# Moving the key-by-value product of the mLSTM sample heads from VectorE to GpSimd

### Which function is being tuned?

```python
# q, k, v: (8, 1, 4, 128); C: (8, 4, 128, 128); w_c, w_s: one factor per sample and head
C_new = w_c * C + w_s * einsum('bhe,bhd->bhed', v, k)      # outer product of value and key
n_new = w_c * n + w_s * k
num   = einsum('bhed,bhd->bhe', C_new, q)
h     = num / max(abs(sum(n_new * q)), exp(-m_new))
```

### What was edited?

GpSimd multiplies the copied keys of a head by the scaled values in place, right after it has issued what comes before in its order: for heads 0 and 1 behind the load of `rec_b` and the store of the normaliser, for heads 2 and 3 behind the load of their state. VectorE no longer does this multiply; before it adds `kb` to the state it waits for `outer_made`.

```diff
+    outer_made = sem("outer_made")
-    ds = Steps(sem("mlstm_decode"), scaled=2, add=1, cq=1, num=1, h=1)
+    ds = Steps(sem("mlstm_decode"), scaled=1, add=1, cq=1, num=1, h=1)
@@ GpSimd
+            def outer_product(h):
+                pool.wait_ge(kb_in[h % 2], 16 * ((H * l + h) // 2 + 1))
+                nc.gpsimd.tensor_tensor(kb[:, h % 2], kb[:, h % 2],
+                                        vs8[:, h].unsqueeze(2).to_broadcast([P, NS_TOK, P]),
+                                        ALU.mult).then_inc(outer_made, 1)
             pool.wait_ge(sn.sem, sn.after("drec", l))
             pool.dma_start(den_rows[l, 0].rearrange("(b h) -> b h", h=H), den8[:, 2]).then_inc(den_stored, 16)
             pool.wait_ge(den_stored, 16 * (l + 1))
             pool.dma_start(rec_b[:].rearrange("p b h -> p (b h)"),
                            den_rows[l].to_broadcast([P, NS_TOK * H])).then_inc(rec_in, 16)
             pool.dma_start(n_s[l], n_s0[:]).then_inc(st_ns, 16)
+            outer_product(0)
+            outer_product(1)
             for h in range(H):
...
                     pool.dma_start(Cs[:, h % 2], ml_C0[l, h + 2]).then_inc(C_in[h % 2], 16)
+                    outer_product(h + 2)
@@ VectorE, mlstm_decode
                 inc(by_token(C_h, w3b[:, h, NS_TOK:2 * NS_TOK]))
-                dve.wait_ge(kb_in[b], 16 * (rep // 2 + 1))
-                inc(by_token(kb[:, b], vs8[:, h]))
                 fill(2)
                 at("scaled")
+                dve.wait_ge(outer_made, rep + 1)
                 inc(tt_op(C_h, C_h, kb[:, b], ALU.add))
```

### What did one profiled run look like?

One profiled execution on the slowest core, in us unless ns is written; L12 is line 12 of the kernel. 1 busy time (PEld: TensorE's weight loads), 2 busy tenths in 40 slices (PEclk: granted clock), 3 DMA queues, 4 the chain that ended last, 5 costly groups with the idle time before them and its releaser, 6 DMA issues.

```text
span 2182.8 us, 38536 instructions
## 1 busy us (share of the span) xinstructions
PE 2073.6 (95%) x15443; PEld 1945.9 (89%) x15443; DVE 1335.9 (61%) x1964; ACT 847.2 (39%) x1175; POOL 209.2 (10%) x344
## 2 busy tenths in 40 slices
PE   7999999999999999999999999995999999999994
PEld 7998889999999999999988899994888888888873
DVE  5554457665555542345543666655788787888876
ACT  4311222543433222234122225433455555555644
POOL 0002231010000000000022310102000000000011
PEclk9999999999999999999999999997999999999996
DMA  4232238557222232222422384633677777787775
GB/s 177 81 116 84 91 103 283 171 180 282 93 89 96 87 97 93 92 88 79 119 86 79 128 278 151 189 99 120 214 241 243 239 249 247 225 262 238 241 263 165
DMA packets 108637, 352.37 MB, mean 161 GB/s; under 512 B 14168, under 2 KB 18328, under 8 KB 108248
## 3 DMA queue, kind: packets, MB, share of 16 engines
q1 hardware_dynamic: 87464, 278.46, 39.6%
q0 software_dynamic: 21056, 72.21, 10.0%
HBM read 304.80 MB, written 46.27 MB: 161 GB/s over the span
## 4 chain that ended last, share of the span: by engine, by line
PE 66%; DVE 14%; issue 7%; DMA 6%; ACT 6%; POOL 1%; ACTq 0%; SPq 0%; DVEq 0%; POOLq 0%
PE ps L1847 52%; PE ps L1841 7%; DVE w_lo L1135 6%; ACT w_hi L761 4%; DMA raw<-slabs 4%; PE ps L2151 3%; DVE gsum L1726 1%; PE ps L2153 1%; DVE usum L1737 1%; PE ps L2165 1%; DVE ma_parts L1767 1%; PE ps L2171 1%; DVE den L1365 1%; DVE yt L1762 0%; DMA mlstm_reciprocals<-den 0%
## 5 line engine op out<-in xcount | busy, mean ns | idle before, releaser
L1135 DVE TENSOR_TENSOR w_lo<-raw,w_hi 128x1024 fp32r<-128x1024 f32 x487 | 601.2, 1235 | 306.0 <-ACT w_hi L761 303.7
L761 ACT ACTIVATE w_hi<-raw 128x1024 fp32r<-128x1024 f32 x488 | 508.9, 1051 | 440.9 <-PE ps L1847 393.4
L1847 PE MATMUL ps<-h_hi,w_hi 128*128 128x260 f32 x2544 | 526.8, 288 | 21.7 <-DVE h_lo L1144 13.6
L1847 PE MATMUL ps<-h_hi,w_lo 128*128 128x260 f32 x2544 | 514.6, 284 | 0.0
L1847 PE MATMUL ps<-h_lo,w_hi 128*128 128x260 f32 x2544 | 513.9, 284 | 0.0
L1847 PEld LDWEIGHTS ps<-h_hi,w_hi 128*128 128x128 f32 x2544 | 396.9, 190 | 36.7 <-DVE w_lo L1135 22.0
L1847 PEld LDWEIGHTS ps<-h_hi,w_lo 128*128 128x128 f32 x2544 | 394.4, 189 | 0.0
L1847 PEld LDWEIGHTS ps<-h_lo,w_hi 128*128 128x128 f32 x2544 | 394.2, 190 | 0.0
L2151 PE MATMUL ps<-hg,w_hi 128*128 128x320 f32 x1408 | 375.3, 349 | 16.2 <-DVE w_lo L1135 12.9
L2153 PE MATMUL ps<-hg,w_lo 128*128 128x160 f32 x1408 | 334.8, 238 | 0.0
L2151 PEld LDWEIGHTS ps<-hg,w_hi 128*128 128x128 f32 x1408 | 266.2, 189 | 36.1 <-DVE w_lo L1135 24.0
(11 more groups left out here) (362 smaller groups left out, 2595.0 us busy)
## 6 DMA issues: line engine op xcount, KB each, us to landing
raw<-slabs SPq DMA_DIRECT2D x489, 512.0 KB, 4.2
gates_kept<-sq SPq DMA_DIRECT2D x64, 260.0 KB, 2.2
gs<-gates_kept POOLq DMA_DIRECT2D x64, 260.0 KB, 3.6
token_slots<-zeros POOLq DMA_DIRECT2D x1, 9600.0 KB, 34.7
rows_in<-token_slots POOLq DMA_DIRECT2D x9, 512.0 KB, 4.4
Cs<-ml_C POOLq DMA_DIRECT2D x8, 512.0 KB, 6.8
kb<-mlstm_key_query_rows POOLq DMA_DIRECT2D x8, 512.0 KB, 6.7
qb<-mlstm_key_query_rows POOLq DMA_DIRECT2D x8, 512.0 KB, 8.2
```

The lines of the kernel that those rows point to most:

```text
L761: nc.scalar.activation(w_hi[:, n % SPL], raw[:, place(n)], ACT.Copy).then_inc(hi_ready, 1)
L1135: tt_op(w_lo[:, n % SPL], raw[:, place(n)], w_hi[:, n % SPL].bitcast(F32), ALU.subtract).then_inc(lo_ready, 1)
L1847: ins = mm(out[:, hf], wgt_part[:, slot, tile], in_part[:, kk, HALF * hf:HALF * (hf + 1)], start=first and not ends and in_part is in_hi, ...
```

### What were the times without the change?

| what | before |
|---|---|
| median of 3 runs | 2181.29 us (2179.46 to 2182.74) |
| the profiled execution | 2184.47 us, span 2182.8 us, granted TensorE clock 0.981 |
| PE busy | 2073.6 us, 95% |
| DVE (VectorE) busy | 1335.9 us, 61% |
| ACT (ScalarE) busy | 847.2 us, 39% |
| POOL (GpSimd) busy | 209.2 us, 10% |
| chain that ended last | PE 66%, DVE 14%, issue 7%, DMA 6%, ACT 6%, POOL 1% |

### Did it help?

The kernel now needs 0.81% more time.

The changed kernel takes 2197.77 us (median of 4 runs, 2195.13 to 2200.46) against 2180.38 us of the kernel before: a ratio of 1.0081, 95% interval 1.0062 to 1.0099. It is slower by 17 us.

What follows compares the result with a forecast made beforehand. The prediction took TensorE to bound the kernel and pace the sample heads. Waits of 4.6 + 5.3 us less 2 us credit gave 8 us on 2181.3, rounded up for contention to 2190 us, range 2183 to 2196.

Steps and rivals of the forecast that it cites:

- TensorE's filler slabs pace the sample heads, so what VectorE sheds is worth little: Sample heads: two filler weight slabs per head, 6.2 us each, outlast VectorE's own work; eight multiplies, 9.8 us, mostly uncredited.
- The first product waits for the round trip; TensorE pauses for it and the gap reaches the end: Head 0: GpSimd's first product follows the reciprocals' round trip; TensorE waits 4.6 us in layer 0, 5.3 in layer 1.
- 9.9 - 2: Both layers: 9.9 us of TensorE waiting for the eviction, less 2 us credited for multiplies taken off VectorE.
- 3 x 1.22 + 0.69 us behind the product: Head 0, VectorE: add, query product, next split, then the eviction freeing an output bank; 4.4 us after the product.
- The rounding up for contention: Whole kernel: 2181.3 + 8 us rounded up to 2190 us for contention between the engines.
- The credit of 1 us per layer: Sample heads: gain from taking the multiplies off VectorE while TensorE sets the pace, 1 us per layer.
- Not slower if VectorE paces heads 1 to 3 and the eight multiplies come back: Heads 1 to 3: 9.8 us back against 9.9 us of waiting, giving 2181 us; chance of same time 0.16.

### Why the direction was right and the size was not

The main cause of the loss: head 0's product stands in GpSimd's order behind the round trip of the reciprocals, so VectorE waits 8.1 us (layer 0) and 8.7 us (layer 1) before an add. Behind that add stands the eviction TensorE needs, and TensorE pauses 8.0 and 8.5 us. Moving the products of heads 0 and 1 ahead of the wait for that round trip, and nothing else, brought the time back to 2184.46 us, a ratio of 1.0003 to the kernel before. The wait by itself, with every product made by VectorE again, gave 2190.05 us, 7 us above the kernel before. The rest came in the same place: the product's own 1.9 us per layer, and the stretched add and the slower restarts below; their shares are read from traces.

- "TensorE's filler slabs pace the sample heads, so what VectorE sheds is worth little": right. Through heads 1 to 3 of layer 0 TensorE finished a slab every 5.77 us without a pause before the change, and no faster with heads 1 to 3 alone on GpSimd, where the ratio is 0.9998 (0.9987 to 1.0009) though VectorE made six multiplies of 1.2 us fewer. Some of what VectorE shed came back in that run as stretch (a split took 2.92 us in place of 1.22), so it does not show TensorE's pace as the only reason.
- "The first product waits for the round trip; TensorE pauses for it and the gap reaches the end": right, and shown by both halves: head 0 alone on GpSimd lost 0.55%, heads 1 to 3 alone nothing.
- The size failed, in the steps that price TensorE's pause and its restart: 8 us were forecast, rounded up to a time of 2190 us, but the sample-head stages of the two layers (from the issue of the reciprocals' store to that of the last state store) grew by 16.9 us in sum, and 2197.77 us lies outside the range of 2183 to 2196. The waits of TensorE for the eviction grew from 4.0 to 17.3 us, by 13.3, where 9.9 - 2 had been forecast. Three terms were off:
  - The step "3 x 1.22 + 0.69 us behind the product" took the add at its price before. The second product follows the first at once and runs beside that add, which took 2.84 and 2.83 us in place of 1.22: 3.2 us. With head 0 alone on GpSimd it took 1.22 us, and the stages were 2.8 us shorter, though that run also took the products of heads 2 and 3 off GpSimd. The rounding up for contention was less than 1 us. The Trainium skill, page "SBUF — State Buffer", section "Who interferes with whom", says that a VectorE instruction with two inputs in SBUF contends with a GpSimd instruction that reads SBUF, and that whichever holds the shared pair blocks the other; the trace agrees (2.84 us against 1.22).
  - The credit of 1 us per layer did not arrive. Without the multiply the first eviction did come earlier, and the pauses before the first slab shrank from 2.07 and 1.66 us to none and 0.80. But that slab then ended earlier and waited longer for the same late eviction: 2 us.
  - TensorE's clock was left out, a cost put at nothing. After the pauses it was granted at half, in both layers. From its restart to the next refill of a weight buffer the slab took 8.56 and 8.29 us, where a restart at the full clock took 6.06 (the kernel with the wait and no product): 4.7 us. The kernel before paid 7.84 - 6.06 = 1.8 us of that in layer 0 of its profile and nothing in layer 1, so 2.9 us are new.
- The sum: 7.9 forecast + 3.2 + 2 + 2.9 = 16.0 of the 16.9 us measured. The split among the three is read from traces; no run changed one of them alone. Two smaller misses nearly cancel: the product took 1.9 us and not 2.2, and the load that ends GpSimd's wait for the round trip was issued 0.4 us later over the two layers.
- "Not slower if VectorE paces heads 1 to 3 and the eight multiplies come back": it did not happen, and even with the products of heads 0 and 1 moved ahead of the wait nothing came back. There the products on GpSimd took up to 2.80 us in place of 1.89, single splits on VectorE 2.92 us in place of 1.22, and head 2 waited 4.9 and 3.6 us for its state, against 0.8 and 0.3 before.

### What carries over to other kernels?

Work handed to an idle engine is priced by where it lands in that engine's order: a product behind a wait of 8 to 10 us cost 17 us, the same product inside that wait nothing. When an in-order engine will wait, look at what stands behind the wait for a third engine (here an eviction), and price that engine's pause with its slower restart (here 1.5 to 2.5 us each, where the clock fell). Check the two engines for collisions: with the products of heads 0 and 1 moved ahead of the wait, VectorE shed eight multiplies, 9.8 us, and five of its other instructions took 7.8 us longer in sum, each beside a product on GpSimd.

### What was new of the hardware?

VectorE and GpSimd instructions that each read two inputs from SBUF excluded one another rather than slowing down in proportion. In the kernel after, the product of head 2 ran from 354.48 for 1.89 us, to 356.37; the split that began at 355.58 took 1.87 us and ended at 357.45, 1.08 us behind the product's end:

```profile
354.48 1.89 POOL L661 TENSOR_TENSOR kb<-kb,vs 128x1024 f32<-128x1024 f32 x1 [2.10 <-DMA kb<-mlstm_key_query_rows]
```

```profile
355.58 1.87 DVE L1146 TENSOR_TENSOR w_lo<-raw,w_hi 128x1024 fp32r<-128x1024 f32 x1 [3.07 <-ACT w_hi L772]
```

An eviction (one input from PSUM, one from SBUF) and a reduction (one input) were not held: beside the product of head 3 (367.62 for 2.48 us) they kept their 0.69 and 1.21 us:

```profile
367.62 2.48 POOL L661 TENSOR_TENSOR kb<-kb,vs 128x1024 f32<-128x1024 f32 x1 [2.40 <-DMA kb<-mlstm_key_query_rows]
```

```profile
367.11 1.23 DVE L1146 TENSOR_TENSOR w_lo<-raw,w_hi 128x1024 fp32r<-128x1024 f32 x1 [1.54 <-ACT w_hi L772]
368.26 0.69 DVE L1460 TENSOR_TENSOR sq<-ps,rs 128x520 f32<-128x520 f32 x1
368.87 1.21 DVE L1430 TENSOR_REDUCE num<-qb 128x8 f32<-128x1024 f32 x1
```

There the split came first, and it was the product that took longer, 2.48 us in place of 1.89.

TensorE's granted clock fell to half behind pauses of 1.82, 1.85 and 2.07 us and stayed full behind pauses of 1.51, 1.66, 1.87 and 2.54 us. In this range the length of the pause alone did not decide; what did is open.
